# A hybrid decoder step: the residual as an input of its own in the weights' queue, and a longer ring of slots for the first units

**Profiler page.** The page is one execution under the profiler, slowest core; times in us unless marked ns, Lnnn a source line. Parts: engine busy times, 40 slices in busy tenths (PEclk is TensorE's granted clock), DMA queues, the critical chain, the costliest instruction groups (busy, mean ns, idle before and its releaser), DMA issues.

```text
span 961.2 us, 14593 instructions; the slowest of 8 cores (942.5 to 961.2 us)
## 1 busy us (share of the span) xinstructions
PE 900.3 (94%) x5317; PEld 662.8 (69%) x5317; DVE 689.2 (72%) x574; ACT 528.3 (55%) x516; POOL 117.2 (12%) x111
## 2 busy tenths in 40 slices
PE   4989999999999999989958999999999999999996
PEld 4867998998899999987524555555555555454453
DVE  4887656366468774657928999888886877777784
ACT  5554634243122224637817767777766666665673
POOL 0011001023237520541000030000000000000000
PEclk9999999999999999999987999999999999999997
DMA  8664635336536573579996999999999999999990
GB/s 270 206 197 170 212 133 186 124 130 72 151 134 214 212 175 119 176 241 315 330 322 197 339 341 343 324 343 340 343 329 341 347 332 332 347 344 328 343 349 33
DMA packets 42021, 242.30 MB, mean 252 GB/s; under 512 B 9184, under 2 KB 9696, under 8 KB 15584
## 3 DMA queue, kind: packets, MB, share of 16 engines
q1 hardware_dynamic: 31104, 220.46, 68.8%
q0 software_dynamic: 4608, 16.78, 5.6%
q10 hardware_dynamic: 6240, 4.13, 1.6%
HBM read 239.19 MB, written 2.17 MB: 251 GB/s over the span
## 4 chain that ended last, share of the span: by engine, by line
PE 66%; DMA 18%; DVE 6%; issue 3%; ACT 3%; another core or an unknown queue 2%; POOL 0%; SPq 0%; ACTq 0%; DVEq 0%; POOLq 0%
PE ps L1385 25%; PE ps L1445 21%; DMA raw<-in_w 15%; PE ps L1449 11%; DVE wl L848 3%; ACT wh L538 2%; DMA page<-in_cache_v,pidx 2%; PE ps L1433 1%; DMA xt<-in_x 1%; PE ps L1499 1%; PE ps L1739 1%; PE ps L1679 1%; PE ps L1669 1%; PE ps L1567 1%
## 5 line engine op out<-in xcount | busy, mean ns | idle before, releaser
L848 DVE TENSOR_TENSOR wl<-raw,wh 128x2048 fp32r<-128x2048 f32 (+1 forms) x209 | 473.5, 2276 | 99.7 <-ACT wh L538 97.6
L538 ACT ACTIVATE wh<-raw 128x2048 fp32r<-128x2048 f32 (+1 forms) x209 | 391.2, 1886 | 101.3 <-DMA raw<-in_w 87.4
L1385 PE MATMUL ps<-uhl,wh 128*128 128x258 f32 x1600 | 205.3, 289 | 15.1 <-ACT wh L538 12.9
L1385 PEld LDWEIGHTS ps<-uhl,wh 128*128 128x128 f32 x1600 | 199.4, 193 | 20.6 <-issue 19.9
L1445 PE MATMUL ps<-wh,u 128*65 128x512 f32 x640 | 161.6, 394 | 1.2 <-ACT wh L538 0.6
L1445 PEld LDWEIGHTS ps<-wh,u 128*65 128x65 f32 x640 | 84.6, 136 | 58.7 <-issue 3.0
L1385 PE MATMUL ps<-uhl,wl 128*128 128x258 f32 x800 | 101.1, 283 | 0.0
L1385 PEld LDWEIGHTS ps<-uhl,wl 128*128 128x128 f32 x800 | 97.7, 189 | 0.5 <-issue 0.5
L1445 PE MATMUL ps<-wh,hid 128*65 128x512 f32 x384 | 96.8, 394 | 1.2 <-ACT wh L538 1.2
L1449 PE MATMUL ps<-wl,u 128*65 128x512 f32 x320 | 87.5, 395 | 2.9 <-DVE wl L848 2.7
L1445 PEld LDWEIGHTS ps<-wh,hid 128*65 128x65 f32 x384 | 51.2, 135 | 39.8 <-issue 5.2
(11 more groups left out here) (312 smaller groups left out, 749.8 us busy)
## 6 DMA issues: line engine op xcount, KB each, us to landing
raw<-in_w SPq DMA_DIRECT2D x203, 1024.0 KB, 17.4
xt<-in_x SPq DMA_DIRECT2D x3, 1032.0 KB, 14.7
raw<-in_w SPq DMA_DIRECT2D x6, 512.0 KB, 14.0
xt<-in_x SPq DMA_DIRECT2D x2, 516.0 KB, 8.8
tab<-in_tables ACTq DMA_DIRECT2D x1, 651.0 KB, 8.2
ht<-in_x ACTq DMA_DIRECT2D x1, 528.0 KB, 57.0
st<-in_state ACTq DMA_DIRECT2D x1, 512.0 KB, 9.9
out_ssm_p<-xdd ACTq DMA_DIRECT2D x1, 512.0 KB, 2.8
```

Of the source, the lines that this page charges most:

```text
L538: A(wh[HSLOT[w]][:, part_], raw[SLOT[w]][:, part_], ACT.Copy).then_inc(hi_done, 1)
L848: tt(wl[SLOT[w]][:, part_], raw[SLOT[w]][:, part_], wh[HSLOT[w]][:, part_].bitcast(F32), ALU.subtract).then_inc(lo_done, 1)
L1385: last = mm(ps[:, bank_pair(f) + i, 0:TH], block_of(w, k, lo), uhl[:, k, part_, i * TH:(i + 1) * TH], start=k == 0 and not lo and part_ == ...
```

**Starting point.**

- time, median of 3: 965.29 us
- the profiled execution's own time: 962.77 us
- its span on the slowest core (core 7): 961.2 us
- spans of the 8 cores: 942.5 to 961.2 us
- PE busy: 900.3 us (94%)
- DVE busy, ACT busy: 689.2 us (72%), 528.3 us (55%)
- bytes moved, mean rate: 242.30 MB, 252 GB/s
- `ht<-in_x`, 528.0 KB, ACT's queue, to landing: 57.0 us
- `raw<-in_w`, 1024.0 KB, SP's queue, x203, to landing: 17.4 us (median)

**Reference program.**

```python
u = _rmsnorm(h, g_mix)
q, k, v, z, xbc, dt = _split_proj(u, w_in)      # 2048 x 5648
mix = concat(diff_attention(q, k, v), mamba2(z, xbc, dt))
h = h + mix @ w_out                              # the residual: h is the layer's input
u = _rmsnorm(h, g_ffn)
h = h + square(relu(u @ w_up)) @ w_down
e = _rmsnorm(p @ w_ple, w_ple_norm) * sigmoid(h @ w_ple_gate)
y = _rmsnorm(h + e, g_final)
```

**Modification.** The residual becomes an input `x_own` with the core's 66 columns stored contiguously. SyncE issues its transfer in the weights' queue, ahead of the unit that goes into the slot `K_SLOT` (the fifth of the second part); ScalarE no longer issues it. The first 10 units rotate over five raw slots and the first 8 over four high slots, with `SPARE` and `K_SLOT`, which belong to the second part, as the extra ones. At the start VectorE finishes the sum of squares before the low halves of units 2 and 3, TensorE multiplies with ones (`sum_of_squares`) between its first two owned units instead of after both, ScalarE takes the high half of unit 5 ahead of the square root, and VectorE takes the low half of unit 4 behind the reciprocal instead of ahead of it.

```diff
+N_LONG = 2
+V_RAW = [RAW_FIRST[(w - 5 * N_LONG) % 4] for w in W_V]
+V_HI = [HI_FIRST[(w - 4 * N_LONG) % 3] for w in W_V]
...
 def ring(first, later):
-    return [first[w % len(first)] if w < W_TWO else later[(w - W_TWO) % len(later)] for w in range(len(UNITS))]
+    long = first + [SPARE if first is RAW_FIRST else K_SLOT]
+    at = len(long) * N_LONG
+    return [long[w % len(long)] if w < at else first[(w - at) % len(first)] if w < W_TWO
+            else later[(w - W_TWO) % len(later)] for w in range(len(UNITS))]
...
             for w in range(2, len(UNITS)):
                 if BEFORE[w] is not None:
                     sp.wait_ge(unit_done, BEFORE[w] + 1)
-                elif w >= W_TWO:
+                if w >= W_TWO and (BEFORE[w] is None or BEFORE[w] < W_TWO):
                     wait_dead(sp, SLOT[w])
+                    if SLOT[w] == K_SLOT:
+                        sp.dma_start(ht, d["x_own"]).then_inc(h_in, 16)
...
                     elif w >= W_TWO:
                         wait_dead(act, HSLOT[w])
+                    elif HSLOT[w] == K_SLOT:
+                        act.wait_ge(x_sq, 4)
+                        act.wait_ge(u_lo, KT)
...
-            hi_upto(5)
+            hi_upto(6)
             act.wait_ge(x_sum, 1)
             A(pair(rstd, TH), ps[:, 4:6, 0:TH], ACT.Sqrt, bias=epsc[:, 0:1], scale=1.0 / D_MODEL).then_inc(x_rt, 1)
             hi_upto(7)
...
-                if s == S_TWO + 1:
-                    act.wait_ge(k_out_done, 16)
-                    act.wait_ge(c_mm, NH)
-                    act.dma_start(ht, d["x"][:, :, PREV:PREV + N]).then_inc(h_in, 16)
...
-            lo_upto(4)
             for n in (2, 1):
                 dve.wait_ge(x_red, 5 - n)
                 tt(part[:, 0:n], part[:, 0:n], part[:, n:2 * n], ALU.add).then_inc(x_red, 1)
-            lo_upto(5)
+            lo_upto(4)
             dve.wait_ge(x_rt, 1)
             dve.reciprocal(rstd, rstd).then_inc(x_rc, 1)
...
                     own_unit(STEP_UNITS[1][0])
+                    sum_of_squares()
                     own_unit(STEP_UNITS[1][1])
-                    sum_of_squares()
```

More of the change, by code:

```diff
@@ L117 @@
 W_V = [W[("V", t)] for t in range(8)]
-V_RAW, V_HI = [RAW_FIRST[w % 4] for w in W_V], [HI_FIRST[w % 3] for w in W_V]
+N_LONG = 2
+V_RAW = [RAW_FIRST[(w - 5 * N_LONG) % 4] for w in W_V]
+V_HI = [HI_FIRST[(w - 4 * N_LONG) % 3] for w in W_V]
 SPARE = 13
@@ L1840 @@
         ins.append({
-            "x": feature_major(x), "p": feature_major(p), "w": w_all, "w_dt": w_dt, "g_mix": np.ascontiguousarray(col(g_mix[0], KT)), "tables": tables(c),
+            "x": feature_major(x), "x_own": feature_major(x[PREV:PREV + N]), "p": feature_major(p), "w": w_all, "w_dt": w_dt, "g_mix": np.ascontiguousarray(col(g_mix[0], KT)), "tables": tables(c),
             "vectors": np.ascontiguousarray(np.concatenate([v[n] for n, _ in VECTORS], 1)),
```

**Estimate beforehand.** It took TensorE to bound the kernel after the first units, and in the second half the weights' transfers as much. 8.7 + 1.9 + about 1.5 = 12 us saved, start 0, gave 953 us, range 946 to 959.

**Effect.** The edit saved 0.91% of the run time.

The changed kernel takes 956.32 us (median of 5 runs, 955.66 to 956.92) against 965.11 us for the kernel before (5 runs, 962.38 to 967.69). The ratio is 0.9909, 95% interval 0.9892 to 0.9926: 8.8 us faster, where 12 had been forecast. The profiled execution took 955.66 us; its slowest core is core 6 with a span of 954.1 us, and the spans of all cores are 944.2 to 954.1 us.

The account below looks back on a forecast made before the run.

Parts of the forecast that it names:

- That the hole goes: Output projection: TensorE's idle time of 15.97 us, waiting for a low half held up by the residual, disappears.
- not 16 us: Second half: not all of the 16 us reaches the end, because the weights stream at full rate around the idle time.
- The stream's loss: Weights' stream around the idle time: only its own idle time can be saved, 8.7 us at 193 instead of 341 GB/s.
- the short packets: Weights' stream in the 20 us before the idle time: 309 GB/s costs another 1.9 us, to be saved.
- about 1.5 us before that: Weights' stream still earlier: a further loss, called perhaps 2 us and entered in the sum as about 1.5 us.
- the new load, put at nothing: Residual's contiguous transfer ahead of a weights unit: expected to land long before 485 us, with no cost in the sum.
- The start, counted as 0 within 2 us: Start: earlier units 3 and 4 and reciprocal (2.3 us) against two low halves behind it and a later root; 0, within 2 us.
- the way to a slower kernel: Start: root waits for the sixth unit, first scaled result some 3 us later, hole gives nothing; 968 us, slower chance 0.02.

**Why the prediction was right in its direction and too high in its size.**

**The cause of the gain.** The kernel is 8.8 us faster because the residual no longer holds up the output projection. With the new load of the residual alone the kernel took 949.1 us against 958.93 us (ratio 0.9899), with the new order and the extra slots at the start alone 960.25 us (1.0023, an interval that holds 1). On the slowest core before, VectorE had stood 18.26 us for the residual and TensorE 16 us behind it; this idle time is called the hole here. After the change no core waits for the residual, and TensorE reaches the UP units 14.5 us earlier on the median core. That the hole goes, as the prediction said, held.

Which property of the new load does it is not shown. On the median core the load is issued at 425.9 us instead of 445.8 and takes 6.6 us instead of 55.3. By an estimate from these numbers the old load, issued at 425.9 us, would have landed near 481 us, before its first use near 486 us, so that an earlier issue alone could have removed most of the hole. No run tried it.

**Why not 16 us.** The prediction said that the transfers of the weights bind the second half as much as TensorE does, and that only the stream's own loss comes back. This held, and it is shown: with half of the bytes left out of the units from the middle of UP to the last DN, while the engines do the same work, the change is worth 15.5 us (942.60 against 927.08) instead of 8.8. In the kernels with all bytes, the 14.5 us at the first UP unit are 6.1 us at the first GT unit. During the hole the stream had run on and filled the slots: 69.0 units had landed at the first UP product before, 67.1 after, and 1.9 units at 340 GB/s are 5.9 us. A DN unit takes 2.61 us with half of the bytes and 2.86 (before) to 2.94 us (after) with all of them.

**The stream's loss.** It was forecast as 8.7 us of idle time, plus 1.9 us that the short packets take, plus about 1.5 us before that, for which no row was shown: 12 us in all. From the first OUT to the first UP product 16.4 units landed in 63.1 us before and 15.2 in 47.3 us after. At 3.08 us a unit (1.0486 MB at 340 GB/s) that is a loss of 12.3 and 0.5 us, so 11.8 us were saved in this stretch. The size was right there on the median core, but not all of it is a gain, as the next step shows.

**The step that failed: the new load, put at nothing.** The prediction counted the time of the short packets as saved and gave the contiguous load no price. Its 528 KB are half a unit (1.6 us at 340 GB/s), and they now move ahead of the weights, before the first OUT product. The 53rd unit of the weights has landed at 450.0 to 452.6 us (median core) in the four kernels with the old load, whichever start they have, and at 454.8 to 456.6 us in the four with the new load. At the first OUT product the changed kernel is 1.3 us late and has 0.6 units less (1.9 us): 3.2 us of the 11.8 are gone before the hole. So the delay goes with the load and not with the start. The unit right behind the new load takes 9.3 to 10.8 us from issue to landing, the same unit without it ahead 7.4 to 7.9 us; it is also issued some 2 us later, and why is not shown.

From the first UP product to the last packet the stream needs 3.144 us a unit instead of 3.127, over 137 units another 2.2 us, for which I have no cause. 11.8 - 3.2 - 2.2 is 6.4 us; the last packet came 6.3 us earlier.

**The start, counted as 0 within 2 us.** Its reasoning failed; its size at the end is not clearly off. It was forecast that the earlier reciprocal and the two low halves behind it cancel. On the median core the reciprocal is not earlier at all (48.4 us before, 48.5 after), the first scaled result comes 2.2 us later (54.2 and 56.4 us), the third X unit starts 4.4 us later and the first K tile comes 3.1 us later. Only from one slowest core to the other does the reciprocal move up, from 51.09 to 48.14 us. On the slowest core after the change, ScalarE takes the square root only after the high half of unit 5, whose landing it awaits for 4.56 us, and the low half of unit 4 stands behind the reciprocal, so that TensorE waits 4.87 us for it in one piece. Four of the 8 cores have such a wait of 3.3 to 6.0 us, and a fifth waits 4.0 us for the low half of unit 2, which VectorE now makes after the sum of squares; before, no wait there was over 2.6 us on any core. With the long wait the granted clock falls to its lower level, and eight products take 3.62 us instead of 2.03. That two low halves stand behind the reciprocal had been said; that one low half would stall TensorE, and that the long wait comes with the lower clock, had not. That the root could wait for unit 5's landing, and the first results come later, had been named as the way to a slower kernel; but most of the start's delay was gone by the second half: the 53rd unit had landed at 452.3 us with the new start alone, against 450.0 to 452.6 us in the three kernels with the old start and the old load.

At the end the new start and the extra slots alone cost 1.3 us by the medians (960.25 against 958.93 us), with an interval from nothing to 4.6 us, so 0 within 2 us isn't refuted. Without the hole on either side (half of the bytes of all UP and DN units left out) the changed kernel took 928.22 us against 926.07: the rest of the change brings nothing, and perhaps costs 2 us.

**The slowest core.** The metric takes the slowest of 8 cores, and the sum was made on core 7, the slowest before. There the forecast size was exceeded: its span went from 961.2 to 946.4 us. But another core, 6, now ends last at 954.1 us. The hole differed by core (VectorE's wait for the residual was 1.0 to 19.2 us before; first UP product at 501.5 to 518.2 us before, 495.8 to 507.7 us after), so one core's gain isn't the chip's.

**What to carry to other kernels.**

A transfer in many short pieces, in another queue than a deep stream, can be in flight for long with few bytes: 528 KB in 2048 pieces took 39.5 to 57.6 us on the cores of the kernel before, and contiguous, ahead of the weights in their own queue, 6.0 to 8.0 us. Issue what is needed late early and contiguously, and price the turn that it takes from the stream, here some 3 us. Where a stream and an engine run near the same rate, price a removed stall by what the stream lost in it, since the rest comes back as waits later; leaving out bytes, with the work kept, shows which of the two it was. When work is moved around a short chain of dependent steps, ask for each engine what now stands behind the chain, and read more than the slowest core: here an operand made after the reciprocal instead of before it held TensorE for up to 6.0 us, and on the median core the reciprocal came no earlier.

**What the runs showed of the hardware.**

On some cores the DMA engines gave the two queues turns packet by packet: 2085 packets of mostly 264 bytes beside 2185 of the weights' queue in 51 us (the kernel before, core 7), and 2014 beside 2018 in 39 us with shorter packets of weights (half of the bytes of the UP and DN units left out, core 5). So on the first of these cores the 528 KB took 57.0 us to land beside the stream, although the packets of its queue kept the engines busy for 6.4% of the 51 us. The Trainium skill, "DMA: Bandwidth & Descriptors", section "Queues, rings and completion order", has each engine alternate between the queues that have work, a packet at a time. The counts of these two cores agree, if each packet of the profile is taken for one. Those of another core don't: with the new start alone, core 0 passed 2132 packets of that queue beside 195 of the weights' in 8 us, and its residual landed after 10.9 us. What decides between the two is not shown.

An idle time of 4.87 us of TensorE at the start came with 6.8 us at the lower granted clock, in which eight products took 3.62 us; all five cores of the changed kernel with a wait of 3.3 us or more there have these 6.8 us. In the same stretch of the kernel before, where no wait was over 2.6 us, the clock was lower for 3.4 us on three cores and not at all on five.
